# Moving two groups of state-space matmuls within a chunk of a one-core encoder layer

## The edit

In TensorE's program of a chunk, two groups of matmuls change their places. `y_out(c, 0)`, with its wait for the states of tile 1, moves from behind `proj(c, 3)` to directly behind `bu(c, 2)`, ahead of the transposes of the attention weights. `bu(c, 3)` moves from behind `proj(c, 3)` to the end of the chunk, behind the matmuls of the attention output. No matmul is added or left out, and no other engine's program changes.

```diff
                 if cur:
                     bu(c, 2, False)
+                    if prev:
+                        pe.wait_ge(y_read, c)
+                    y_out(c, 0)
                 if prev:
                     pe.wait_ge(wgt_ready, c)
                     pe.transpose(bank[:, 5, 0:P], wgt[:, 0:P], ident[:])
...
                 if cur:
                     proj(c, 3, not prev)
-                    bu(c, 3, False)
-                    if prev:
-                        pe.wait_ge(y_read, c)
-                    y_out(c, 0)
                 if not cur:
                     for m in range(4):
                         glu_rest(m)
...
                     pe.matmul(bank[:, 6, TP:T], v_nat[0:TS, 2, :], wT[0:TS, 448:480], start=False, stop=True).then_inc(a_ready, 1)
+                if cur:
+                    bu(c, 3, False)
```

## What the kernel has to compute

```python
def trunk_layer(x, p, k_cache, v_cache, h0_re, h0_im, lw):
    proj = x @ lw['w_in']                        # D_MODEL 2048 -> q | k | v | u, 1024 columns each
    q = proj[..., :W_ATTN].reshape(bsz, L, N_HEADS, HEAD_DIM)       # 8 heads x 128
    ...
    u = proj[..., 3 * W_ATTN:]
    attn = stick_breaking(q, k_all, v_all, q_pos, k_pos).reshape(bsz, L, W_ATTN)
    ssm, h_re, h_im = s5_ssm(u, ...)
    merged = jnp.concatenate([rms_norm(attn, lw['g_attn']), rms_norm(ssm, lw['g_ssm'])], axis=-1)
    h = layer_norm(ALPHA * x + merged @ lw['w_out'], ...)
    moe = hier_moe(h, ...)                       # 32 experts, 2 a token
    ple = jax.nn.sigmoid(h @ lw['ple_w_gate']) * (p @ lw['ple_w_proj'])
    x_new = layer_norm(ALPHA * h + moe + ple, ...)

def s5_ssm(u, h0_re, h0_im, ...):
    bu = jnp.einsum('blgc,gpc->blgp', uf, b_bar)                    # 64 groups of 16 channels, 64 states each
    _, h = lax.associative_scan(_linear_combine, (a, bu), axis=1)
    y = jnp.einsum('blgp,gcp->blgc', h, c).real + d_skip * uf
    z = jax.nn.gelu(y)
    out = z * jax.nn.sigmoid(z @ w_glu + b_glu)
```

## The kernel as it stood

| what | value |
|---|---|
| time, median of 3 runs | 1826.8 us (1824.88 to 1831.95) |
| profiled execution | 1824.88 us, span 1823.2 us |
| TensorE busy, matmuls (PE) | 1513.8 us, 83% |
| VectorE busy (DVE) | 530.0 us, 29% |
| GpSimd busy (POOL) | 242.7 us, 13% |
| mean granted TensorE clock | 0.953 of full speed |

### Its profile

The page is one execution under the profiler, slowest core; times in us unless marked ns, Lnnn a source line. Parts: engine busy times, 40 slices in busy tenths (PEclk is TensorE's granted clock), DMA queues, the critical chain, the costliest instruction groups (busy, mean ns, idle before and its releaser), DMA issues.

```text
span 1823.2 us, 23688 instructions
## 1 busy us (share of the span) xinstructions
PE 1513.8 (83%) x8676; PEld 943.3 (52%) x8676; DVE 530.0 (29%) x1000; ACT 160.3 (9%) x321; POOL 242.7 (13%) x380
## 2 busy tenths in 40 slices
PE   5979999999998688887877877878878778787774
PEld 3656677777776664543543544534435435443342
DVE  6858889873101610100010010001001000100006
ACT  3101111113000200000000000000000000000001
POOL 3628666600000200000000000000000000000004
PEclk9989999999999699999999999999999999999997
DMA  6695555543693189999999999999999999999974
GB/s 168 168 213 137 136 138 153 148 141 101 179 316 130 60 297 332 395 369 380 392 379 379 389 388 374 389 383 382 380 381 396 369 381 390 387 381 390 385 291 155
DMA packets 330370, 533.41 MB, mean 293 GB/s; under 512 B 26368, under 2 KB 174944, under 8 KB 309536
## 3 DMA queue, kind: packets, MB, share of 16 engines
q1 hardware_dynamic: 313504, 487.80, 76.2%
q0 software_dynamic: 3712, 27.26, 6.2%
q10 hardware_dynamic: 13120, 17.90, 3.2%
HBM read 498.91 MB, written 34.01 MB: 292 GB/s over the span
## 4 chain that ended last, share of the span: by engine, by line
PE 43%; DMA 33%; SPq 10%; DVE 9%; issue 4%; POOL 1%; ACT 1%; DVEq 0%; ACTq 0%; POOLq 0%
DMA e_ring<-in_w_exp_up_dram 24%; PE bank L978 19%; PE bank L1267 7%; PE bank L1285 6%; SPq L578 5%; SPq L551 5%; DMA e_ring<-in_w_exp_gate_dram 3%; DMA w_ring<-in_w_in_dram 3%; PE bank L1198 2%; PE bank L1251 2%; PE bank L1128 2%; DVE e_ring L1469 1%; DMA e_ring<-in_w_exp_down_dram 1%; PE bank L1012 1%; PE bank L1020 1%
## 5 line engine op out<-in xcount | busy, mean ns | idle before, releaser
L1267 PE MATMUL bank<-e_ring,xT_exp 128*64 128x256 f32 x4096 | 507.7, 399 | 169.2 <-DMA e_ring<-in_w_exp_gate_dram 106.2
L1267 PEld LDWEIGHTS bank<-e_ring,xT_exp 128*64 128x64 f32 x4096 | 291.3, 143 | 396.3 <-DMA e_ring<-in_w_exp_gate_dram 150.0
L978 PE MATMUL bank<-xT,w_ring 128*128 128x288 f32 x1024 | 260.4, 413 | 13.8 <-DMA w_ring<-in_w_in_dram 13.1
L1285 PE MATMUL bank<-e_ring,hidT 128*64 128x512 f32 x1024 | 231.6, 599 | 41.3 <-DMA e_ring<-in_w_exp_down_dram 24.8
L978 PEld LDWEIGHTS bank<-xT,w_ring 128*128 128x128 f32 x1024 | 194.7, 193 | 70.9 <-DMA w_ring<-in_w_in_dram 13.2
L978 PE MATMUL bank<-hT,w_ring 128*128 128x288 f32 x896 | 221.7, 408 | 0.0
L1743 DVE TENSOR_TENSOR hid<-bank,sig_exp 128x256 f32<-128x256 f32 x32 | 13.6, 425 | 662.9 <-ACT sig_exp L929 662.9
L978 PEld LDWEIGHTS bank<-hT,w_ring 128*128 128x128 f32 x896 | 170.2, 191 | 46.1
L1285 PEld LDWEIGHTS bank<-e_ring,hidT 128*64 128x64 f32 x1024 | 69.2, 137 | 182.3 <-issue 112.9
L725 POOL DMA_INDIRECT e_ring<-expert_rows_out,idx x6 | 5.6, 928 | 1134.8 <-ACT all_stored_mark L754 1133.3
L1754 DVE COPY rows<-bank 128x512 f32<-128x512 f32 x32 | 22.1, 692 | 248.8 <-PE bank L1285 248.8
(11 more groups left out here) (298 smaller groups left out, 1138.3 us busy)
## 6 DMA issues: line engine op xcount, KB each, us to landing
e_ring<-in_w_exp_gate_dram SPq DMA_DIRECT2D x128, 1024.0 KB, 14.6
e_ring<-in_w_exp_up_dram SPq DMA_DIRECT2D x128, 1024.0 KB, 14.4
e_ring<-in_w_exp_down_dram SPq DMA_DIRECT2D x128, 1024.0 KB, 15.4
w_ring<-in_w_in_dram SPq DMA_DIRECT2D x32, 1024.0 KB, 6.3
expert_rows_out<-hT POOLq DMA_DIRECT2D x11, 1536.0 KB, 12.3
w_ring<-in_w_out_dram SPq DMA_DIRECT2D x16, 1024.0 KB, 7.2
w_ring<-in_w_ple_gate_dram SPq DMA_DIRECT2D x16, 1024.0 KB, 21.0
w_ring<-in_ssm_w_glu_dram SPq DMA_DIRECT2D x4, 1024.0 KB, 5.1
```

The source lines that it names most:

```text
L978: last_mm = pe.matmul(out, weights(k), moving[:, k, :], start=(k == 0), stop=(k == n - 1))
L1267: mm = pe.matmul(gu[h * B:(h + 1) * B, s % 2, :], xT_exp[:, k % 8, k // 8, :], w[:, kk, h * FH:(h + 1) * FH], start=(s == 0 and kk == 0), ...
L1285: mm = pe.matmul(bank[h * B:(h + 1) * B, 3 + n, :], hidT[:, j % 2, j // 2, :], e_ring[:, 8 + j, h * DH2 + n * 512:h * DH2 + (n + 1) * 512] ...
```

## Measured

New time over old: 1.024, so slower.

The kernel became slower: 1873.5 us (median of 4 runs, 1869.59 to 1876.54) against 1829.4 us (4 runs) for the kernel before on the same chip, a ratio of 1.024 with a 95% interval of 1.0217 to 1.0262. The sign was forecast; the 44 us are about twice what was forecast, and 1873.5 us lies above the range that was given.

A forecast was written before the change was run, and what follows sets the result against it. The prediction took TensorE, busy 45 of 45 us mid-chunk, to set the pace; 5 or 6 stalls of 4.1 us and 0 to 3 us, about 23 us, gave 1850 us. It forecast 1849 us, range 1833 to 1862 us.

The forecast's parts named there:

- The sign: For the whole kernel: slower; the chance of slower by over 0.5% was put at 0.83.
- the length of the stall: TensorE ahead of the moved contraction of tiles 0 and 1: stands still about 4.1 us a chunk, nothing giving it back.
- the sum: Over the chunks: 5 or 6 times 4.1 us and 0 to 3 us, about 23 us.
- the work behind the stall: TensorE after the wait: 1.2 us of contraction, 0.7 of transposes, 8 of projection, some 1.5 of attention output.
- the late inputs of tile 3: At the chunk's end: there at 279.8 us instead of 272.8, VectorE idles 3 us, next 8 us projection covers tile 3.
- the up to 3 us: Last chunk: late tile 3 less covered by the gate matmuls behind it, for perhaps 3 us.
- The rival with the smaller loss: In the chunks: VectorE catches up once, only one or two stalls paid, near 1831 us; within 0.5% had chance 0.13.

## Looking back

### Why the direction was right and the size wrong

**The main cause.** After the change TensorE stands still for 7.9 us in each of chunks 2 to 6, in front of the contraction of tiles 0 and 1, until VectorE has the states of tile 1; nothing gives that back, because TensorE sets the pace of a chunk (218.6 of 221.4 us busy in these five chunks before the change). They take 268.2 us instead of 221.4 us, and the 46.8 us of difference are the 46.8 us of the two spans (1870.0 and 1823.2 us). With the contraction moved alone the kernel took 1873.1 us, like the whole change with 1873.5; with the inputs of tile 3 moved alone it took 1825.8 us, a ratio of 1.000 to the kernel before.

**Why tile 1 is late.** The large steps of GpSimd's table for the next chunk run at the same time. In the whole change tile 1 takes 13.6 us (from 14.4 to 28.0 us behind the scores) and tile 2, with the table done, 6.3 us. With the table held back until tile 0 was done, tile 1 was ready as TensorE came to the contraction, and the kernel took 1829.9 us, a ratio of 1.0009 (0.9992 to 1.0026). The lengthened operations of tile 1 are those that read two tensors from SBUF: the scans 4.05 us instead of 1.62, the product of two SBUF tensors 2.36 us instead of 0.76. The products of a PSUM bank with the table, which read one tensor from SBUF, are not lengthened (0.73 to 0.76 us in all 56 of them from chunk 1 on). The trace of the kernel before shows one of them beside a step of GpSimd of 1.28 us, and right behind it a sum of two SBUF tensors that takes 1.51 us instead of 0.46:

```profile
268.84 1.28 POOL L473 TENSOR_TENSOR rows<-hT 128x512 f32<-128x512 f32 x1
...
269.37 0.74 DVE L1462 TENSOR_TENSOR e_ring<-bank,rows 128x576 f32<-128x576 f32 x1
270.14 1.51 DVE L1464 TENSOR_TENSOR e_ring<-e_ring 128x288 f32<-128x288 f32 x1
```

Two inputs in SBUF are not the only case: in the same chunk a copy of 128x4 elements with one input in SBUF took 1.65 us instead of 0.17 beside a step of GpSimd of 2.12 us.

The Trainium skill, page "SBUF — State Buffer", section "Who interferes with whom", states that a VectorE instruction with two SBUF inputs contends with a GpSimd instruction that reads SBUF, and that the shared ports are a lock and not a split. This case agrees with its first half, by the 2.36 us against 0.76 us, and with the second, by where the operations end. In the kernel after, the product of 2.36 us ran from 227.42 to 229.78 us and the step of GpSimd beside it from 227.27 to 229.17 us; the last state of tile 1 ran from 232.88 to 233.74 us and the step beside it from 232.72 to 233.43 us. The product ended 0.61 us behind the end of the step and the state 0.31 us, a little less than their usual durations, 0.76 and 0.45 us. So they did their work when the step had ended, and not slowly beside it. All 44 operations of VectorE that took over 0.25 us longer than usual between 140 and 440 us of this trace show the same: the step had begun first, and from its end to theirs it is their usual duration less 0.12 to 0.18 us.

**The step that failed: the length of the stall.** The prediction read one chunk of the trace before the change, in which TensorE came to the place at 262.9 us and tile 1 was done at 267.0 us, and put that 4.1 us into each chunk. That was the chunk with the least lateness. Counted from the scores, TensorE comes to the place at about 20 us, and in chunks 2 to 6 tile 1 was done at 27.9, 28.0, 24.3, 26.7 and 25.2 us; the chunk read was the third of them. Here are two of the other four in the trace before, chunks 3 and 5, each with TensorE's inputs of tile 2 and VectorE's last state of tile 1:

```profile
217.02 1.23 PE L1012 MATMUL bank<-e_ring 32*128 32x288 f32 x4
225.19 0.86 DVE L1478 TENSOR_TENSOR e_ring<-e_ring 128x288 f32<-128x288 f32 x1
...
305.35 1.23 PE L1012 MATMUL bank<-e_ring 32*128 32x288 f32 x4
311.56 1.52 DVE L1478 TENSOR_TENSOR e_ring<-e_ring 128x288 f32<-128x288 f32 x1
```

Over all five the lateness was 6.2 us on average, which would have made five stalls 31 us. In the kernel after, tile 1 is done at 28.0 us in every chunk, and the stall is 7.9 us each time. How late tile 1 was went with the place of GpSimd's work for the next chunk. In chunks 2 and 3 GpSimd began 2.1 and 1.0 us ahead of the end of the scores, and tile 1 was latest. In chunks 4 to 6 it had waited for its inputs from DRAM and began later (0.3 us behind, 0.3 us ahead and 1.3 us behind), so that part of its large steps fell on tile 2. The start is not all of it, as chunk 6 began last and was not the least late. In the chunk read the wait took 16.7 us:

```profile
243.03 0.40 POOL L671 TENSOR_TENSOR e_ring<-e_ring,coef 128x128 f32<-128x128 f32 x1 [16.68 <-DMA e_ring<-in_ssm_c_im_dram]
```

After the change a chunk is longer, those inputs are there in time, GpSimd waits for TensorE's transposes instead (97.8 us in total in this stage, against 17.5 us before), and its work begins at the same place of every chunk, 1.0 us ahead of the end of the scores, with its large steps on tile 1. The change thus set the timing at which its own stall is as long as in the latest of the five chunks before. Five stalls of 7.9 us are 39.6 us, where the sum had five or six of 4.1 us.

**What was left out: TensorE's clock.** The prediction took the work behind the stall at its full-speed durations. After 7.9 us of standing still the granted clock is 0.50 of full speed, the 1.2 GHz level, for the contraction and the transposes, and is back only within the projection (0.91 over the 9 us behind them in one chunk). The contraction takes 2.13 us instead of 1.16, the projection 8.03 to 10.71 us instead of 8.03. With the stall filled by matmuls of no use the clock stayed at 1.00, the five chunks took 255.6 us instead of 268.2, and the kernel 1861.7 us instead of 1873.5. So some 12 us of the loss are the clock.

The Trainium skill, page "TensorE: Matmul & The Clock Gate", section "What's actually happening", says that the array's clock is throttled by default and that activity releases it; 0.50 behind the stall and 1.00 with the stall filled agree with that.

**The sum of a chunk.** 53.6 us less 44.3 us are 9.4 us: 7.9 us of waiting and 2.5 us of clock, less about 1 us. About half of this last part is what the order before had of its own in short waits: its trace shows waits of TensorE for VectorE of 0.78, 0.94, 0.33 and 0.72 us in four of the five chunks, 2.8 us in all. Some 0.3 us a chunk go with the inputs of tile 3: with these moved alone TensorE was busy for 217.0 us in the five chunks, and before for 218.6. The rest stays open.

**Where the prediction held.** It said that VectorE is late where it works beside GpSimd's tables, that TensorE has no idle time to absorb the stall, that the late inputs of tile 3 would idle VectorE but be covered by the next projection, and that the last chunk would have tile 1 in time, as GpSimd is still there. VectorE idled for 6.9 to 9.6 us a chunk, where 3 us were expected, and still paid nothing: the contraction of tiles 2 and 3 behind the projection did not wait. In the last chunk tile 1 is done 18.7 us behind the scores, and the chunk takes 41.8 us, 0.5 us less than before; the up to 3 us that were put down for it did not come. In chunk 0 there was a stall as well, 4.5 us, but in the next chunk TensorE waits for weights anyway, and that wait fell from 13.1 to 5.0 us.

**The rival with the smaller loss.** It held that VectorE would catch up after one or two stalls. It can't: VectorE begins a chunk with the scores, which TensorE makes. When TensorE is late, VectorE's beginning moves with it, and the same lateness comes back in each chunk: 28.0 us behind the scores in all five.

### What to carry to other kernels

When a wait on another engine is moved earlier in the program of the engine that sets the pace, read the distance between the two events in every round of the loop, not in one, and ask which third engine sets it; the spread over the rounds says that something drifts against the loop, and the change may fix it at its worst place. A stall of TensorE as long as these 7.9 us is to be priced with the work behind it at the lower clock, 2.5 us a stall here. An idle time that has about the length of the loss need not be its cause: moving each part of the change alone told TensorE's stall from VectorE's idle time, where the trace of the whole change showed both.

### What the runs showed of the hardware that was not expected

Fifteen matmuls that compute nothing needed made the kernel 12 us faster than the same program without them, because TensorE's clock stayed at 1.00 instead of falling to 0.50. And VectorE's scans and products went from 1.62 to 4.05 us and from 0.76 to 2.36 us beside large GpSimd operations, since each ended its usual duration, less 0.12 to 0.18 us, behind the end of the GpSimd step that had begun before it; the lengthened total moved from tile 1 to tile 2 almost unchanged (13.6 us, then 13.9 to 14.1 us) when GpSimd's work was held back.
